# Gate blocks moved from the attention into the projection, head norms' powers on GpSimd, another norm order, one barrier less

## What was changed

- `ADA_T` now counts blocks: only four blocks of `ada_w` (chunk 3) are made in the attention, each spread over two heads, two raw chunks per head; the gate's four blocks (chunk 2) become blocks 16 to 19 of the pieces, `STEP_RATE` is new, and their sums may stand at chunk 3 of a product too.
- The gate's rows are stored whole (`PARTED` loses chunk 2), so one accumulating transfer replaces four.
- The root of the head norm and VectorE's reciprocal become a multiply-add and a power of -0.5 on GpSimd.
- `stage_end(1)` is gone; single waits stand in its place. ScalarE issues the first loads of the heads ahead of the last stores of the projection.
- `dve_modulate`, used by three norms, scales two tiles, subtracts for both, and puts the split of the product's last chunk behind the first pair.

```diff
--- before.py
+++ after.py
...
 MIX_M = 13
-ADA_A, ADA_T = 8, 1
-ADA_M, M_BUF = 16, 6
+ADA_A, ADA_T = 8, 4
+ADA_M, M_BUF = 20, 6
 ADA_L, L_BUF = 16, 3
 Q_AT = ADA_A
-Q_ALL = Q_AT + ADA_T * HEADS
+Q_ALL = Q_AT + ADA_T
 SCAN = [[0, 1, 2, 3], [1, 0, 3, 2]]
...
         mrow_zero = sem("mrow_zero")
-        PARTED = [(0, 2), (0, 3)]
+        PARTED = [(0, 3)]
         late_in = [sem(f"late_in{b}") for b in range(L_BUF)]
...
-        def dve_modulate(dve, n0, tiles, cols, hi, lo):
-            per = NB // (tiles * P)
-            nb = KT // per
-            def low(i):
-                n = n0 + i
-                dve.wait_ge(tr_hi, n + 1)
-                nc.vector.tensor_tensor(lo(i), tmpa[:, n % 2, :].rearrange("p (a t) -> p a t", a=per), hi(i),
-                                        ALU.subtract).then_inc(tr_lo, 1)
-            for i in range(nb):
-                n = n0 + i
-                dve.wait_ge(tr_ps, n + 1)
-                if n >= 2:
-                    dve.wait_ge(tr_lo, n - 1)
-                for seg in range(2):
-                    k, (g, sh) = (i, cols[seg]) if per == 1 else (2 * i + seg, cols[0])
-                    ins = nc.vector.tensor_scalar(tmpa[:, n % 2, seg * 256:seg * 256 + 256],
-                                                  ps[:, n % 4, seg * 256:seg * 256 + 256],
-                                                  g[:, k:k + 1], sh[:, k:k + 1], ALU.mult, ALU.add)
-                ins.then_inc(tr_ts, 1)
-                if i:
-                    low(i - 1)
-            low(nb - 1)
+        def dve_modulate(dve, n0, col, hi, lo, behind_first):
+            g, sh = col
+            for c in range(NCH):
+                for n in (n0 + 2 * c, n0 + 2 * c + 1):
+                    dve.wait_ge(tr_ps, n + 1)
+                    if n >= 2:
+                        dve.wait_ge(tr_lo, n - 1)
+                    for seg in range(2):
+                        k = 2 * (n - n0) + seg
+                        ins = nc.vector.tensor_scalar(tmpa[:, n % 2, seg * SEQ:(seg + 1) * SEQ], ps[:, n % 4, seg * SEQ:(seg + 1) * SEQ],
+                                                      g[:, k:k + 1], sh[:, k:k + 1], ALU.mult, ALU.add)
+                    ins.then_inc(tr_ts, 1)
+                for n in (n0 + 2 * c, n0 + 2 * c + 1):
+                    dve.wait_ge(tr_hi, n + 1)
+                    nc.vector.tensor_tensor(lo(n - n0), tmpa[:, n % 2, :].rearrange("p (a t) -> p a t", a=2), hi(n - n0),
+                                            ALU.subtract).then_inc(tr_lo, 1)
+                if c == 0:
+                    behind_first()
...
             if n == 0:
-                pool.wait_ge(ada_st, 16 * 4)
+                pool.wait_ge(mrow_st, 16 * ADA_M)
             pool.dma_start(gate[:, :], mod_d[l, g:g + 1, c * D:(c + 1) * D].to_broadcast([P, D]), accum_op=ALU.add).then_inc(gate_in, 16)
             eng.drain().then_inc(bar, 1)
-            eng.wait_ge(bar, 4 * n)
+            eng.wait_ge(bar, 4 * (n - 1))
...
-            return (0, (16 + b) * NB) if b < 8 else (1, (b - 8) * NB)
+            if b < 8:
+                return 0, (16 + b) * NB
+            return (1, (b - 8) * NB) if b < 16 else (0, (b - 8) * NB)
...
-        STEP_RATE = [3, 1, 7, 4, 4, 8, 3, 3, 7, 7, 7, 8, 8]
+        STEP_RATE = [3, 1, 8, 5, 5, 8, 6, 6, 8, 8, 9, 9, 9]
         M_STEPS = [0]
...
             t = next(j for j in range(len(M_STEPS)) if M_STEPS[j] >= (b + 1) * KT) + 1
-            while t % NCH not in (1, 2) or t in M_SUM:
+            while t % NCH == 0 or t in M_SUM:
                 t += 1
...
             if m >= 1:
-                pe.wait_ge(mix_ev_a, evacuated(m - 1, c - 1))
+                pe.wait_ge(mix_ev_a if c < 3 else mix_ev_d, evacuated(m - 1, c - 1))
             pe_partition_sums(pe, mix_bank(m + 1, c - 1), macc[b % 3]).then_inc(mrow_ps, 1)
...
         at_o, at_std2, at_on, at_ot, at_y = (sem(n) for n in ("at_o", "at_std2", "at_on", "at_ot", "at_y"))
+        at_ms, at_ok = sem("at_ms"), sem("at_ok")
         SC_BANKS = [2, 3, 6, 7]
...
             gate_bias(pool, 0, 2)
-            for g in range(4):
+            for g in range(parts_of(0, 2)):
                 gate_part(pool, 0, 0, 2, g)
...
-            pool.wait_ge(ada_st, 16 * HEADS)
+            pool.wait_ge(ada_st, 16 * ADA_T)
             pool.wait_ge(mrow_st, 16 * ADA_M)
...
                 dve_rdiag(dve, q, steps)
-                dve_split_chunk(dve, m, NCH - 1)
-                dve_modulate(dve, tr0, 2, [(gcol[:, q + 1, :], mcol[:, o:o + 16])],
-                             lambda i: xa_hi[:, 2 * i:2 * i + 2, :], lambda i: xa_lo[:, 2 * i:2 * i + 2, :])
+                dve_modulate(dve, tr0, (gcol[:, q + 1, :], mcol[:, o:o + 16]), lambda i: xa_hi[:, 2 * i:2 * i + 2, :],
+                             lambda i: xa_lo[:, 2 * i:2 * i + 2, :], lambda: dve_split_chunk(dve, m, NCH - 1))
...
             sp.wait_ge(lo_done, 4 * MIX_M)
-            with sp.Fori(0, HEADS) as i:
-                q = i + Q_AT
-                send_ada(sp, 0, i * NB + Q_AT * NB, ("ada", q - 1))
+            for i in range(ADA_T):
+                send_ada(sp, 0, (16 - ADA_T + i) * NB, ("ada", Q_AT + i - 1))
...
                 pool.wait_ge(mix_st[b], 16 * (stored(MIX_M - 1, b) - stored(3, b)))
-            stage_end(pool, 1)
...
             rwkv_pool(pool, True)
+            st = at["st"]
+            nc.gpsimd.memset(st[:, 56:58], -0.5).then_inc(at_ok, 1)
+            for i in range(HEADS):
+                pool.wait_ge(at_ms, i + 1)
+                if i:
+                    pool.wait_ge(at_on, i)
+                pool.wait_ge(at_ok, i + 1)
+                nc.gpsimd.tensor_scalar(st[:, 46:48], st[:, 40:42], 1.0 / P, NORM_EPS, ALU.mult, ALU.add).then_inc(at_ok, 1)
+                pool.wait_ge(at_ok, i + 2)
+                nc.gpsimd.tensor_tensor(st[:, 48:50], st[:, 46:48], st[:, 56:58], ALU.pow).then_inc(at_std2, 1)
             rwkv_pool(pool, False)
...
+            def act_head_loads(act):
+                act.wait_ge(turn_st, 32 * len(TURNS))
+                for b in range(4):
+                    act.wait_ge(mix_st[b], 16 * (stored(5, b) - stored(3, b)))
+                act.dma_start(at["k"][:, :, 0:NB], qkv_d[:, AW:AW + NB].rearrange("(t p) n -> p t n", p=P)).then_inc(at_qk_in, 16)
+                act.dma_start(at["q"][:, :, 0:NB], qkv_d[SEQ:TOK, 0:NB].rearrange("(t p) n -> p t n", p=P)).then_inc(at_qk_in, 16)
+                act.dma_start(at["v"][:, :, 0:NB], qkv_d[:, 2 * AW:2 * AW + NB].rearrange("(t p) n -> p t n", p=P)).then_inc(at_v_in, 16)
             def rows_at(m, c):
...
                         nc.scalar.activation(stage[:, b, 0:n], ps[:, mix_bank(m, b), 0:n], ACT.Copy).then_inc(mix_ev_a, 1)
+                if m == MIX_M - 1:
+                    act_head_loads(act)
                 for b, dst, r, t0 in mix_out(m) if m >= 4 else []:
                     act.dma_start(dst, stage[0:r, b, 0:TOK - t0]).then_inc(mix_st[b], 16)
-            stage_end(act, 1)
             A = at
-            act.dma_start(A["k"][:, :, 0:NB], qkv_d[:, AW:AW + NB].rearrange("(t p) n -> p t n", p=P)).then_inc(at_qk_in, 16)
-            act.dma_start(A["q"][:, :, 0:NB], qkv_d[SEQ:TOK, 0:NB].rearrange("(t p) n -> p t n", p=P)).then_inc(at_qk_in, 16)
-            act.dma_start(A["v"][:, :, 0:NB], qkv_d[:, 2 * AW:2 * AW + NB].rearrange("(t p) n -> p t n", p=P)).then_inc(at_v_in, 16)
-            act_lora_loads(act)
...
                 act.wait_ge(at_o, i + 1)
+                if i:
+                    act.wait_ge(at_std2, i)
                 for t in range(2):
-                    steps.inc(nc.scalar.activation(A["junk"][:, t, :], ps[:, 5, t * P:(t + 1) * P], ACT.Square,
-                                                   accum_out=A["st"][:, 40 + t:41 + t]))
-            def root(i):
-                steps.wait()
-                if i:
-                    act.wait_ge(at_on, i)
-                nc.scalar.activation(A["st"][:, 46:48], A["st"][:, 40:42], ACT.Sqrt, scale=1.0 / P, bias=epsc[:, 0:1]).then_inc(at_std2, 1)
-                act.wait_ge(at_std2, i + 1)
+                    ins = nc.scalar.activation(A["junk"][:, t, :], ps[:, 5, t * P:(t + 1) * P], ACT.Square,
+                                               accum_out=A["st"][:, 40 + t:41 + t])
+                ins.then_inc(at_ms, 1)
...
                         keys(n + 1)
-                    if n:
-                        root(n - 1)
+                    if n == 0:
+                        for b in range(4):
+                            act.wait_ge(mix_st[b], 16 * (stored(MIX_M - 1, b) - stored(3, b)))
+                        act_lora_loads(act)
+                        act.wait_ge(mrow_st, 16 * ADA_M)
                     if n == 5:
                         first_exponentials()
-                    if n < HEADS:
-                        act_ada(act, 0, (n + Q_AT) * NB, n + Q_AT, 0, n * 16, 0)
+                    if n < HEADS and n % 2:
+                        i = n // 2
```

(22 more changed lines are left out.)

## The program it belongs to

```python
def reference(x, c, ctx, c_ctx, ada_w, ada_b, ...):
    s_lat = jax.nn.silu(c)
    for i in range(DEPTH):
        m_lat = jnp.split((s_lat @ ada_w[i] + ada_b[i])[:, None, :], ADA_CHUNKS, axis=-1)
        hn_lat = modulate(rms_norm(h_lat, norm1_g[i]), m_lat[0], m_lat[1])
        ...
        h_lat = h_lat + m_lat[2] * y_lat
        h_lat = h_lat + m_lat[5] * squared_relu_mlp(modulate(rms_norm(h_lat, norm2_g[i]), m_lat[3], m_lat[4]),
                                                    mlp_w1[i], mlp_w2[i])

def even_mixer(hn_lat, hn_ctx, w_in, w_out, ...):
    p_lat = hn_lat @ w_in            # the projection: 2048 x 6560
    p_ctx = hn_ctx @ w_in
    ...
    def finish(o):                   # the head norm
        return (rms_norm(o, ap['subln']) * (1 - lam_init)).reshape(o.shape[:2] + (A_WIDTH,))
```

## The kernel as it stood

| what | before |
|---|---|
| time, median of 3 (lowest to highest) | 3206.43 us (3204.93 to 3207.31) |
| the profiled execution: time; span in the trace | 3208.18 us; 3206.5 us |
| PE busy | 2996.7 us (93%) |
| DVE busy | 2174.4 us (68%) |
| ACT busy | 1256.9 us (39%) |
| POOL busy | 217.7 us (7%) |
| DMA | 640.78 MB, mean 200 GB/s |
| granted clock of TensorE, mean | 0.971 |

### Profiler output for the unedited kernel

One profiled execution on the slowest core, in us unless ns is written; L12 is line 12 of the kernel. 1 busy time (PEld: TensorE's weight loads), 2 busy tenths in 40 slices (PEclk: granted clock), 3 DMA queues, 4 the chain that ended last, 5 costly groups with the idle time before them and its releaser, 6 DMA issues.

```text
span 3206.5 us, 53014 instructions
## 1 busy us (share of the span) xinstructions
PE 2996.7 (93%) x22382; PEld 2459.8 (77%) x22382; DVE 2174.4 (68%) x2675; ACT 1256.9 (39%) x1520; POOL 217.7 (7%) x394
## 2 busy tenths in 40 slices
PE   5899999788888987999999999989989999999999
PEld 2588988546777776888888888889857888888887
DVE  3677766476888786577787777849964555555554
ACT  1322221164444443334344434447543333334342
POOL 1000000001000000012212121100000000000000
PEclk9799999898999998999999999999999999999999
DMA  9976887791000031668888788845425555655553
GB/s 332 352 271 237 317 296 255 261 367 45 15 13 14 16 75 45 226 218 292 283 289 300 269 296 280 287 139 182 154 69 177 164 196 184 197 186 192 189 182 131
DMA packets 306025, 640.78 MB, mean 200 GB/s; under 512 B 19035, under 2 KB 23937, under 8 KB 303585
## 3 DMA queue, kind: packets, MB, share of 16 engines
q1 hardware_dynamic: 269280, 529.94, 49.2%
q0 software_dynamic: 28384, 94.76, 8.9%
q10 hardware_dynamic: 8128, 12.72, 1.1%
HBM read 623.81 MB, written 13.40 MB: 199 GB/s over the span
## 4 chain that ended last, share of the span: by engine, by line
PE 84%; DVE 9%; DMA 4%; issue 2%; ACT 1%; ACTq 0%; SPq 0%; POOLq 0%; POOL 0%; DVEq 0%
PE ps L461 48%; PE ps L479 15%; PE ps L481 8%; DMA raw<-in_ada_w_dram 4%; PE ps L1678 2%; PE ps L2443 1%; DVE rw_scl L1352 1%; DVE rw_mb L1369 1%; PE ps L398 1%; PE ps L1836 1%; PE ps L1788 1%; DVE rw_mt L1372 1%; DVE rw_scc L1355 1%; PE ps L1585 1%; PE ps L1604 1%
## 5 line engine op out<-in xcount | busy, mean ns | idle before, releaser
L438 DVE TENSOR_TENSOR split_lo<-raw,split_hi 128x2048 fp32r<-128x2048 f32 (+1 forms) x372 | 849.8, 2286 | 477.9 <-ACT split_hi L426 469.7
L426 ACT ACTIVATE split_hi<-raw 128x2048 fp32r<-128x2048 f32 x368 | 702.7, 1913 | 1136.4 <-PE ps L461 795.0
L479 PE MATMUL ps<-xa,split_hi 128*128 128x512 f32 x2048 | 722.0, 398 | 6.2 <-ACT xa L633 6.2
L481 PE MATMUL ps<-xa,split_lo 128*128 128x256 f32 x2048 | 573.8, 280 | 0.0
L479 PEld LDWEIGHTS ps<-xa,split_hi 128*128 128x128 f32 x2048 | 384.5, 188 | 101.4 <-ACT xa L633 7.1
L461 PE MATMUL ps<-split_hi,hT_hi 128*128 128x512 f32 x1024 | 399.5, 390 | 0.0
L461 PE MATMUL ps<-split_hi,hT_lo 128*128 128x512 f32 x1024 | 398.5, 389 | 0.0
L461 PE MATMUL ps<-split_lo,hT_hi 128*128 128x512 f32 x1024 | 398.4, 389 | 0.0
L481 PEld LDWEIGHTS ps<-xa,split_lo 128*128 128x128 f32 x2048 | 386.5, 189 | 0.2
L461 PEld LDWEIGHTS ps<-split_hi,hT_hi 128*128 128x128 f32 x1024 | 192.2, 188 | 41.5 <-issue 1.8
L461 PEld LDWEIGHTS ps<-split_hi,hT_lo 128*128 128x128 f32 x1024 | 192.2, 188 | 40.2
(11 more groups left out here) (406 smaller groups left out, 4423.8 us busy)
## 6 DMA issues: line engine op xcount, KB each, us to landing
raw<-in_mlp_w_dram SPq DMA_DIRECT2D x256, 1024.0 KB, 5.5
raw<-in_ada_w_dram SPq DMA_DIRECT2D x64, 1024.0 KB, 9.6
raw<-in_mix_in_w_dram SPq DMA_DIRECT2D x48, 1024.0 KB, 5.6
raw<-in_conv_pw_w_dram SPq DMA_DIRECT2D x48, 1024.0 KB, 5.2
gate<-in_ada_w_dram SPq DMA_DIRECT2D x172, 256.0 KB, 5.0
line<-in_ada_w_dram POOLq DMA_DIRECT2D x171, 256.0 KB, 5.1
late<-in_ada_w_dram POOLq DMA_DIRECT2D x85, 256.0 KB, 5.2
tmpa<-in_ada_w_dram SPq DMA_DIRECT2D x84, 256.0 KB, 4.9
```

The source lines that it names most:

```text
L426: nc.scalar.activation(split_hi[:, c, :, 0:n], raw[:, c, :, 0:n], ACT.Copy).then_inc(hi_done, 1)
L438: nc.vector.tensor_tensor(split_lo[:, c, :, 0:n], raw[:, c, :, 0:n], split_hi[:, c, :, 0:n], ALU.subtract).then_inc(lo_done, 1)
L479: pe.matmul(ps[:, base + j, :], split_hi[:, c, kk, j * P:(j + 1) * P], both, start=(k == 0), stop=False, skip_group_check=True)
L481: mm = pe.matmul(ps[:, base + j, 0:SEQ], split_lo[:, c, kk, j * P:(j + 1) * P], xa_hi[:, k, :], start=False, stop=(k == KT - 1), skip_grou ...
```

## Timing with the edit

Change in run time: +0.6%.

The changed kernel takes 3227.51 us (median of four runs, 3221.10 to 3228.93) against 3206.06 us (median of four, 3204.93 to 3207.31): ratio 1.006, 95% interval 1.0045 to 1.0075. It is slower by 0.6%, which is small but clear of the noise. The profiled execution took 3227.88 us, its span is 3226.2 us.

What follows compares the result with a forecast made beforehand. It took transfers to bound the attention for two thirds of its length. Gains of 27 (attention), 7 (barrier) and 9 (norms), less 8 (stalls) and 2 (sums), made 33 us less: about 3174 us, between 3160 and 3190.

Steps and rivals of the forecast that it cites:

- the charge for the projection: Projection: 64 more pieces cost 8 us of stalls at the row sums, and four more sums cost 2 us.
- the two short blocks: Projection, where the rate goes from 3 to 6 pieces: VectorE needs 7.3 us per TensorE chunk of 5.8 us.
- The rival that was named: Whole projection: VectorE and transfers fall behind, some 25 us; with slow powers in the attention, 3215 us; slower had chance 0.03.
- Its other half: Attention: the power on GpSimd takes several us per head in front of VectorE's outputs, eating the attention's gain.
- The attention: From first keys to last values: four blocks fewer and no table loads give 25 to 30 us less, taken as 27.
- The 11.42 us: Attention: TensorE stands 11.42 us for one chunk of the arriving blocks, a sign that transfers bind.
- VectorE's 57.9 us in 80 us: Attention, 640 to 720 us: VectorE busy about 10.5 us per head, against 12 to 16 us that a head took.
- GpSimd's root: Attention: the root goes to GpSimd, so ScalarE loses two table loads of 1.28 us per head.
- The barrier: Between projection and attention: ending it gives back about 7 us, not 12, as loads still precede the keys on ScalarE.
- The norms: Three norms: with pairs ahead of VectorE's 2.29 us split, TensorE starts about 3 us earlier each, 9 us in all.

## Afterwards

### Why the prediction was wrong

Forecast was 3174 us, from 33 us of net gain; measured were 3227.5 us, about 21 us slower.

**The main cause** is the projection. Making the gate's four blocks there as 64 more pieces lengthened it from 483.7 to 530.3 us. TensorE stood 32.2 us, nearly all of it at row sums (TensorE's sum of a finished block over the partitions) that waited for VectorE's last piece, or for ScalarE's reading of such a row, against 0.7 us before. The rest, some 15 us, is four more sums and the stretches at the halved clock behind the waits (mean clock 0.91 from 320 to 400 us, 1.00 before). With the gate's blocks back in the attention and all else of the change kept, the projection took 483.8 us and the kernel 3184.8 us, faster than before with ratio 0.9927.

**The step that failed** is the charge for the projection: 8 us of stalls at the row sums and 2 us for four more sums, where 46.6 us were measured. Three things were wrong in it.

- It charged only the two short blocks, where six pieces and a split don't fit into TensorE's 5.8 us. The long blocks it put at nothing, without a reason; by busy time alone they look safe, since a split and eight pieces, 2.3 + 8 x 0.83 = 8.9 us, fit into a chunk of 11.1 us. Around a product's end that sum doesn't hold: VectorE's copies stand behind the pieces, ScalarE's next split behind those copies (12.3 us once), VectorE's next split behind ScalarE's. These holds were there before (11.9 us at the same place) and did no harm; with more pieces behind them and a sum one chunk behind its last piece, TensorE waited 4.3 to 5.8 us each in blocks 8 to 10 of the projection. With 11 of the 20 sums one chunk later, these three among them, and no piece less, the three waits shrank to 0.75 us in all and the kernel took 3201.5 us. The projection was still 28 us longer than before, so the place of the sums is some 19 of the 46.6 us.
- It named VectorE's time and the transfers but not what they do together. They lie close to each other: with a piece's work on VectorE cut from 0.75 to 0.35 us, 16.9 us of 25 us of waits at four sums stayed, with a quarter of the bytes transferred 16.6 us, with both 7.1 us.
- It priced a wait at its length. Behind each wait of 2.43 us and more TensorE ran at half the clock or little above (0.50 to 0.62) for some microseconds; and a sum at a product's last chunk, new with the change, holds the next product for another 2.4 us.

The rival that was named, VectorE and the transfers behind through the whole projection, was right in kind, though the waits lie at four sums of blocks 6 to 10 and hardly any in the last two blocks; it had 25 us for this, half of what it was. Its other half, a power of several microseconds in each head, did not happen. Slower had a chance of 0.03.

**The attention** was to give 27 us and gave 11.7 us. Two readings behind the 27 us were wrong. The 11.42 us that were taken as TensorE standing for a chunk are the transfer's own time in the chain that ended last; TensorE's longest wait for a raw chunk there was 2.17 us, all nine such waits were 9.0 us, and from 640 to 720 us it was busy 66.3 us of 80. The move of the blocks was worth little: with eight blocks in the attention it took 109.1 us, with four 102.9 us, so another limit stood close behind the transfers. And VectorE's 57.9 us in 80 us is some 9.3 us for a head of 12.9 us, not 10.5 us. From the second head's values to the last's, a head took 10.6 us instead of 12.9 us, with VectorE busy 54.0 of 63.7 us. GpSimd's root was taken as free in the likeliest case. The power costs only 0.7 us, and ScalarE's table loads of 1.28 us around the root went, but the first power stood behind a transfer and loads on GpSimd's queue and held VectorE for 10.56 us. With that one power moved ahead, the interval between the first two heads fell from 21.2 to 13.2 us and the attention took 95.3 us, 19 us less than before; the other 8 us of the forecast were not there.

**The barrier** was to give 7 us and gave 7.7 us: from the last copies to the first scores it is 4.8 us instead of 12.5 us. **The norms** were to give 3 us each, 9 us in all. The first gave 2.9 us, but only 1.26 us of it before its product; 0.84 us came twice inside it. The split of 2.29 us no longer stands ahead of the first modulation. From the last values to the end 11.3 us came off; what made the 2 to 3 us beyond the norms is open.

The Trainium skill ("ScalarE: Activation LUTs", section "What ACT_TABLE_LOAD costs") gives 1283 ns for a table load, and the traces here agree with 1283 ns each. It adds about 1380 ns of drain to every switch. In the trace before, the load at 645.31 us starts 0.01 us after the activation ahead of it ended, and the next activation starts 0.02 us after the load: here a switch took 1.3 us, and the measurement decides.

### What to carry to other kernels

Work moved "behind" a busy engine costs nothing only if its consumers come to it late enough: look, for each wait on it, at how much of the helpers' work stands between the last event that lets them start and that wait, copies and splits in their program order included, and not at their busy share. Check both limits at once, since taking one away may show the next a few microseconds behind. A transfer's time in the chain that ended last isn't time that an engine stood: read the wait itself. A short operation moved to an idle engine inherits that engine's queue, so look at what it stands behind before counting it as free.

### What the runs showed of the hardware

- Raising two numbers per partition to a power takes 0.69 to 0.72 us on GpSimd, its multiply-add 0.18 to 0.21 us as a rule.
- A wait of 10.42 us on TensorE brought the mean granted clock from 375 to 390 us to 0.66; in the same stretch without the wait it was 1.00. Behind six waits of 2.43 us and more the clock was 0.50 to 0.62 for the next 4 to 5 us, behind one of 1.44 us it was 1.00.
- A multiply-add of 128x128 instead of 128x512 float32 took 0.35 instead of 0.75 us on VectorE, and a piece of 64 KB instead of 256 KB landed after 3.2 instead of 5.0 us (medians).
- Cutting the pieces' bytes to a quarter brought the rate in the stretch from 360 to 440 us down from 322 to 186 GB/s, and yet 8.93 us of wait stayed there: the stretch isn't bound by bandwidth alone.
